# Hybrid decoder layer: score products and low-rank products as 64x64 blocks over the four squares of TensorE's array

### What is the reference?

```
h = rms_norm(x, attn_norm_g);  z = h @ w_in                    # T = 1024, D = 1024
attn_out = sliding_window_attention(q, ka, va, sinks)
zs = zr + (zr_prev - zr) * rwkv_mu                             # xr, xk, xv, xw, xa, xg
w_log = -softplus(-(w0 + tanh(xw) @ w2)) - 0.5                 # low-rank product, rank 64
decay = exp(-exp(w_log))
a     = sigmoid(a0 + xa @ a2)                                  # low-rank product, rank 64
g     = sigmoid(xg) @ g2
kk = normalised(xk * k_k);  k = xk * (1 + (a - 1) * k_a)
# 8 heads of 64; a_t = -kk, b_t = kk * a
def step(S, (rt, wt, kt, vt, at, bt)):
    sa = S @ at
    S  = S * wt + outer(sa, bt) + outer(vt, kt)
    return S, S @ rt
x = x + concat([attn_out, (norm(y) + bonus) * g]) @ w_out
x = x + square(relu(rms_norm(x) @ w_up)) @ w_down
out = rms_norm(x, final_norm_g)
```

### Which lines change?

Two steps of TensorE are cut into smaller products. In `lora`, each product had 64 rows by 128 stationary columns and 128 moving columns; now there are two, each with 64 stationary columns, and they write the lower and the upper 64 partitions of the bank. In `lb`, each product had the 64 columns of keys and the 64 of b stationary together and 64 moving columns of a; now keys and b are separate products that write the lower and the upper 64 partitions. The results lie where they lay, and waits, semaphores and the order of steps are the same.

```diff
                 for a in range(PAIRS):
-                    c = slice(a * P, (a + 1) * P)
-                    ow = product(bank("lora_w")[:, c], w2a2_s[0:64, c], tw[0:64, :])
-                    oa = product(bank(name)[:, c], w2a2_s[64:P, c], zT[64:P, RWA, tile(t)])
+                    for half in range(2):
+                        c = slice(a * P + half * CHUNK, a * P + (half + 1) * CHUNK)
+                        ow = product(bank("lora_w")[rows(half), tile(a)], w2a2_s[0:64, c], tw[0:64, :])
+                        oa = product(bank(name)[rows(half), tile(a)], w2a2_s[64:P, c], zT[64:P, RWA, tile(t)])
                 ow.then_inc(filled("lora_w"), 1)
                 oa.then_inc(filled(name), 1)
...
                 o = [None, None]
-                for a, c, g, cols in blocks():
-                    o[g] = product(per_c(bank(f"lb{g}"), c)[:, a, :], halves(keys_b, g)[:, a, 2 * c:2 * c + 2, :],
-                                   halves(at[t % 2], g)[:, a, rows(c)])
+                for a in range(PAIRS):
+                    for c in range(CHUNKS):
+                        for half in range(2):
+                            for g in range(2):
+                                o[g] = product(per_c(bank(f"lb{g}"), c)[rows(half), a, :], halves(keys_b, g)[:, a, 2 * c + half, :],
+                                               halves(at[t % 2], g)[:, a, rows(c)])
                 for g in range(2):
                     o[g].then_inc(filled(f"lb{g}"), 1)
```

### Where does the old version spend its time?

The page is one execution under the profiler, slowest core; times in us unless marked ns, Lnnn a source line. Parts: engine busy times, 40 slices in busy tenths (PEclk is TensorE's granted clock), DMA queues, the critical chain, the costliest instruction groups (busy, mean ns, idle before and its releaser), DMA issues.

```text
span 451.5 us, 14692 instructions; the slowest of 8 cores (448.6 to 452.3 us)
## 1 busy us (share of the span) xinstructions
PE 432.3 (96%) x6386; PEld 377.1 (84%) x6386; DVE 317.4 (70%) x501; ACT 241.2 (53%) x420; POOL 166.9 (37%) x184
## 2 busy tenths in 40 slices
PE   5999999999999979999999999999999999999993
PEld 4787888888999968999999999988987788888882
DVE  0883845544798555767668585776389899999993
ACT  3961000000543244657484756667835788787871
POOL 2747887322469253637474563640210000000000
PEclk9899999999999988999999999999999999999998
DMA  7979112111156650000000000010145999999921
GB/s 187 317 269 305 44 46 86 56 40 55 29 159 204 181 178 3 5 4 5 3 5 4 4 4 5 5 49 3 51 142 132 314 314 312 341 335 316 322 82 46
DMA packets 16047, 56.01 MB, mean 124 GB/s; under 512 B 2160, under 2 KB 2160, under 8 KB 15984
## 3 DMA queue, kind: packets, MB, share of 16 engines
q1 hardware_dynamic: 15984, 55.09, 38.7%
HBM read 54.56 MB, written 0.52 MB: 122 GB/s over the span
## 4 chain that ended last, share of the span: by engine, by line
PE 71%; issue 22%; DMA 2%; DVE 2%; ACT 1%; POOL 1%; SPq 0%; POOLq 0%; ACTq 0%
PE bank L1605 26%; PE bank L1552 17%; PE bank L1557 7%; PE bank L1524 4%; PE bank L1529 4%; DMA w_raw<-in_w_units 2%; PE bank L1862 2%; PE bank L1852 2%; PE bank L1876 2%; PE bank L1841 2%; DVE w_lo L1215 1%; PE bank L1827 1%; PE bank L1701 1%; PE bank L1930 1%; POOL wu_lo L926 1%
## 5 line engine op out<-in xcount | busy, mean ns | idle before, releaser
L1215 DVE TENSOR_TENSOR w_lo<-w_raw,w_hi 128x1024 fp32r<-128x1024 f32 x72 | 85.2, 1221 | 4.3 <-ACT w_hi L625 1.7
L625 ACT ACTIVATE w_hi<-w_raw 128x1024 fp32r<-128x1024 f32 x72 | 75.3, 1059 | 15.5 <-PE bank L1936 11.9
L926 POOL TENSOR_TENSOR wu_lo<-w_raw,wu_hi 128x512 fp32r<-128x512 f32 (+1 forms) x20 | 43.7, 2187 | 55.9 <-ACT wu_hi L625 55.8
L625 ACT ACTIVATE wu_hi<-w_raw 128x1024 fp32r<-128x1024 f32 x20 | 20.9, 1054 | 81.2 <-PE bank L1552 58.9
L625 ACT ACTIVATE GX<-bank 128x512 f32<-128x512 f32 (+1 forms) x80 | 39.7, 548 | 18.4 <-PE bank L1605 18.2
L1215 DVE TENSOR_TENSOR ET<-bank,level 128x256 f32<-128x256 f32 x80 | 30.2, 418 | 26.2 <-PE bank L1605 25.7
L991 POOL TENSOR_TENSOR ss<-ss,neg_half 128x1 f32<-128x1 f32 (+1 forms) x3 | 2.8, 927 | 108.9 <-DVE ss L1507 92.1
L1605 PE MATMUL bank<-ET,GX 64*64 64x64 f32 x1280 | 33.5, 224 | 2.8 <-issue 2.8
L1552 PE MATMUL bank<-h_hi,wu_hi 128*128 128x512 f32 x112 | 34.9, 393 | 0.0
L1552 PE MATMUL bank<-h_lo,wu_hi 128*128 128x512 f32 x112 | 34.5, 389 | 0.0
L1552 PE MATMUL bank<-h_hi,wu_lo 128*128 128x512 f32 x112 | 34.5, 389 | 0.0
(11 more groups left out here) (235 smaller groups left out, 1089.2 us busy)
## 6 DMA issues: line engine op xcount, KB each, us to landing
w_raw<-in_w_rest SPq DMA_DIRECT2D x72, 512.0 KB, 8.9
w_raw<-in_w_units SPq DMA_DIRECT2D x20, 512.0 KB, 10.3
xs<-in_x_t SPq DMA_DIRECT2D x8, 512.0 KB, 11.9
x<-in_x_own SPq DMA_DIRECT2D x1, 512.0 KB, 3.3
gf_s<-in_g_final SPq DMA_DIRECT2D x1, 512.0 KB, 6.0
out<-y_out SPq DMA_DIRECT2D x2, 256.0 KB, 2.3
w2a_s<-in_w2a SPq DMA_DIRECT2D x1, 256.0 KB, 15.9
g_s<-in_g SPq DMA_DIRECT2D x1, 256.0 KB, 15.8
```

The source lines that it names most:

```text
L625: return nc.scalar.activation(o, i, f, **kw)
L926: G.tensor_tensor(flat(wu_lo[n % UNIT_RING][:])[:, c], w_raw[n % RAW][:, c], flat(wu_hi[n % UNIT_RING][:])[:, c].bitcast(F32), ALU.subtrac ...
L1215: return V.tensor_tensor(o, a, b, op)
```

### What were the times without the change?

| | us |
|---|---|
| median of 3 runs | 454.2 |
| span of the slowest core in the profiled execution | 452.3 |
| span by the page | 451.5 (448.6 to 452.3 over the 8 cores) |
| TensorE busy | 432.3 (96%) |
| VectorE busy | 317.4 (70%) |
| ScalarE busy | 241.2 (53%) |
| GpSimd busy | 166.9 (37%) |
| chain that ended last | TensorE 71%, issue 22%, DMA 2%, VectorE 2% |
| of that, products made through the helper of line 1605 | 26% |

### What was predicted before the run?

The prediction took TensorE to bound the kernel where the change acts. Savings of 0.90 us (scores) and 0.22 us (low-rank products) a tile, 8 x 1.12 = 9.0 us, gave 445.2 us, range 442.0 to 449.5 us.

### Faster or slower?

Slower: a run takes 0.65% more time than it did.

The changed kernel takes 457.92 us (median of 20 runs) where the kernel before takes 454.64 us (20 runs): a ratio of 1.0065 with a 95% interval of 1.0043 to 1.0086. It is slower by about 3 us, where 9 us less had been forecast. The ratio leaves out a few executions in which the cores of one die ran at a lower clock and took longer.

The account below looks back on a forecast made before the run.

Parts of the forecast that it names:

- That TensorE bounds this stage: Where the change acts, TensorE was put at 71% of the chain that ended last, with VectorE and ScalarE waiting for it.
- The scores of keys and b with a: Score products on TensorE: 32 records a tile become 64 narrow ones, 1.94 to 1.04 us, saving 0.90 us a tile.
- The low-rank products: Low-rank products on TensorE: 16 records a tile become 32 narrow ones, 1.09 to 0.87 us, saving 0.22 us a tile.
- The sum of 1.12 us a tile: Savings on score and low-rank products together, per tile on TensorE; over eight tiles 9.0 us.
- nearly all of it lies on the path: TensorE's stage has no slack and the next starts when it ends, so nearly all of the 9.0 us should show.
- only instructions are added: Same arithmetic on TensorE, with 384 more records of products and as many weight loads; no time was charged for them.
- The masked copies of VectorE: VectorE's copies for the next level end at 199.80, so part of the low-rank saving may come back as a wait.
- The strongest way to end slower: Narrow score products limited to some 40 ns a record by instruction supply or weights: 5 us more, 459 us; slower by over 2%: 0.05.

### Why was the prediction wrong?

The main cause of the measured outcome is the supply of instructions to TensorE. The change cuts the same arithmetic into 768 more instructions (14,692 to 15,460) and runs it in less time, and the instructions don't arrive any faster: in a run of 512 such narrow products (1,024 MATMUL records), made in place of one tile's scores, TensorE made 128 records in 2.09 us and then stood for 1.64 us, one packet of 256 instructions every 3.72 us. In the changed kernel idle time with nothing visible to wait for rose from a mean of 3.1 to 9.0 us a core, at whole multiples of 256 instructions. That cancels the gain: the mean of the cores went from 451.2 to 451.5 us where 9 us less had been forecast. The slowest core, which is the metric, is 2.4 us longer in the profiled execution, mostly in a stretch with one long stall of the same kind near 160 us and a low clock behind it, told further below.

By the Trainium skill, "Runtime: NRT & Kernel Launch", section "Instruction fetch mechanics", instructions are refilled in blocks of 16 KiB or 256 instructions: the trace agrees, with 0.87 MB in 53 packets and 127 + 127 records between two stalls. The same section holds that this fetch is hidden because the engine issues more slowly than it is filled; here it is not, as 3.72 us against 2.09 us show, and the measurement decides.

How close the kernel was to this limit can be counted on a tile without a stall, in the changed kernel (core 6; the numbers behind the length are busy time and records of TensorE and of its weight loads):

```profile
227.02:246.36 19.34, 19.23 (x674) 17.79 (x669) 14.18 (x36) 12.66 (x30) 10.50 (x11) 1.00 0.02 5
```

A tile has 669 weight loads and as many MATMUL records (674 count the ones in flight at the edges too), with 15 other instructions of TensorE 1,353 in all. At 3.72 us for 256 they need 19.7 us, an estimate, which is more than the 19.34 us of this tile and less than the 20.6 us of the mean. Before, a tile had 1,257 instructions, 18.3 us by the same estimate, and took 20.4 us in the mean. So before the change the supply kept up over a tile, and after it a tile can't stay at its own pace, even without the uneven demand inside it.

Point by point:

- That TensorE bounds this stage, with the other engines waiting for it: right. Its products follow one another without a gap before, 20.29 us a tile.
- The scores of keys and b with a, forecast to fall from 1.94 to 1.04 us a tile: right, 1.02 us measured.
- The low-rank products, forecast to fall from 1.09 to 0.87 us: right, 0.88 us measured.
- The sum of 1.12 us a tile: 0.95 us in a tile without a stall (20.29 to 19.34 us), so slightly too large; where the other 0.17 us of the sum went is open.
- That nearly all of it lies on the path and that only instructions are added: this step failed. It took the pace of 16 to 27 ns a record from groups of 32, which are short against a packet of 256 instructions, and counted the added instructions as free. Five tiles of the repeated part take 103.0 us after against 101.9 before: 4.8 us gained by the products, and 5.9 us lost, of which 4.1 us are visible idle time. This idle time follows the instructions: 0.1 us in the five tiles before, 1.1 us with the low-rank products alone cut (32 instructions more a tile), 3.8 us with the scores alone cut (64 more), 4.2 us with both (96 more). That the wide score products (61 ns a record) had been a stretch in which the supply caught up fits this, but was not tested apart from the count.
- The masked copies of VectorE as the wait to fear: no stall named VectorE; they all read "issue".
- The strongest way to end slower, narrow products limited by instruction supply: the mechanism was right and its form wrong. It was put as 40 ns on each score record; in fact each group goes at full speed and the stall of 0.2 to 1.6 us stands at the packet's boundary, wherever that falls, also in the scores of a with b, in the products that apply the solution or in the next level. It counted instructions by the record and not by the packet, and was held unlikely. The measured ratio lies within 2%, which had been given 0.48, but as a smaller gain and not as this loss.

That the stalls come from supply and not from the products is shown by adding work: with one more wide product per tile in front of the low-rank products, 1.02 us for 4 instructions, the changed kernel took 463.35 us where the kernel before took 463.44 us on the same chip (ratio 1.0005), while the idle time fell from a mean of 9.0 to 4.0 us. Of the 8.2 us of added work the shorter stalls pay 5.0 us, and the lower clock between 160 and 175 us costs 1.1 us a core instead of 2.8, another 1.7 us; the rest isn't accounted for. The traces with and without the added work come from two chips.

On the slowest core most of the 2.4 us lies in the stretch with the long stall. In both kernels one packet near 160 us, in or right behind heavy weight traffic, is late, by 2.0 to 3.9 us on every core before and by 3.55 to 4.4 us on five cores after, and the granted clock falls behind it to half, from the higher of its two levels (2.4 GHz) to the lower (1.2 GHz). The changed kernel on its slowest core, and on its fastest, whose longest stall was 1.4 us (last columns: clock, DMA share, GB/s):

```profile
165.00:170.00 5.00, 5.00 (x74) 4.24 (x73) 2.02 (x4) 2.26 (x5) 0.49 (x1) 0.50 0.00 0
170.00:175.00 5.00, 5.00 (x131) 4.48 (x124) 2.03 (x6) 2.46 (x6) 3.54 (x4) 0.59 0.01 3
```

```profile
165.00:170.00 5.00, 4.36 (x187) 3.99 (x178) 2.60 (x7) 3.28 (x10) 3.00 (x3) 1.00 0.01 3
170.00:175.00 5.00, 3.87 (x133) 3.67 (x133) 3.28 (x10) 1.69 (x3) 0.00 (x0) 1.00 0.02 5
```

The slowest core ended at 454.7 us and the fastest at 446.2, and the metric takes the slowest. Read from the clock between 160 and 175 us (one minus the clock, times the 15 us), the lower level cost 1.7 to 3.4 us on every core before. After, it cost nothing on three cores, 1.7 us on one and 5.1 us on four, and the mean is 2.8 us both times. So the change did not make this loss larger in all but spread it less evenly, and the slowest core before (452.3 us) and after (454.7 us) differ by 1.6 us already at the third transposition of the norms, by 0.6 us more after five tiles, and by 0.1 us more at the end.

That the weight traffic brings the long stall and, with it, the low clock is shown by fetching the weights spread over the recurrence: in the kernel before, the long stall and the fall of the clock behind it both went away. The change then cost 5.2 us (460.19 against 454.99 us), so there is a loss without them. It is not the loss of the change alone, as the spread traffic now falls beside the short stalls: the five tiles took 107.9 us with both and 103.0 us with the change alone. How much of the 3 us of the metric each of the two brings is read from one execution's cores and not shown by a run of its own.

What stays open: with the low-rank products alone cut, a step with few short stalls (idle 4.3 us on average), the kernel came out at 1.0075 of before on a slower chip, and with the scores alone cut at 1.0026. The parts don't add up to the whole, and the supply theory had expected the former at 1.001 at most. In both traces the five tiles take about what they took before (102.1 and 101.7 us against 101.9), and the low clock between 160 and 175 us costs more, 3.9 and 4.9 us a core against 2.8. Whether this is the change or the draw of one execution can't be told from one trace each, and for the slower chip there is no trace of the kernel before.

### What carries over to other kernels?

Before cutting products into smaller ones, count instructions as well as columns: on this kernel TensorE gets 256 instructions (128 float32 product records with their weight loads) per 3.72 us in a long run, so a long stretch whose packets are used up faster gains nothing from better use of the array. A pace read from a group shorter than a packet doesn't carry over to a longer stretch. Idle time called "issue" in the middle of a group, at equal counts of instructions, is the sign; heavy weight traffic at that moment makes it several times longer, and a lower clock may follow. Where the metric is the slowest of several cores, read the mean of the cores beside it: here the mean stayed and the spread grew.

### What was not expected of the hardware?

- Instruction packets come 3.72 us apart in the long run of narrow products (3.62 and 3.82 us in two places of the changed kernel's own tiles) with a DMA share of only 0.02; behind a stretch with a share of 0.77 the wait for one was 3.9 us.
- In a run of 1,024 records the first gap came after 67 on all eight cores, so hardly anything had been fetched ahead, although five of them had not stalled for some 70 us before.
- The granted clock in the changed kernel between 160 and 175 us was 0.66 on the four cores whose longest stall there was 3.8 to 4.4 us, 0.89 on the one with 3.55 us, and 1.00 on the three whose longest was 1.2 to 1.6 us.
